# First weight block in halves, low parts in pairs of tiles, 30 fill matmuls at the start, GLA matmuls in another order

### What is the reference?

```python
def first_block(x, p, ...):
    h = rms_norm(x, norm_mix_w[i])
    proj = h @ w_in[i]                      # q_a, k_a, v_a, q_g, k_g, v_g, r_g, gate_lr
    y_a = chunked_band_attention(q_a, k_a, v_a, att_rel_bias[i])
    o_g = gated_linear_attention(q_g, k_g, v_g, log_a)        # GLA: 4 heads, chunks of 64
    y_g = rms_norm(o_g, gla_norm_w[i]) * jax.nn.silu(r_g)
    x = x + jnp.concatenate([y_a, y_g], axis=-1) @ w_out[i]
    ...                                     # feed-forward with a convolution, then p-gated sum

def gated_linear_attention(q, k, v, log_a):
    ...
    o_intra = jnp.einsum('bnhij,bnhjv->bnhiv', attn, vc)
    chunk_update = jnp.einsum('bnhjd,bnhjv->bnhdv', k_to_end, vc)
    ...                                     # scan: S = dec * S + upd, S_prev before each chunk
    o_inter = jnp.einsum('bnhid,bnhdv->bnhiv', q_dec, S_prev)
    o = o_intra + o_inter
```

### Which lines change?

Four things. ScalarE and VectorE split unit 0 in two halves of 1024 columns, and TensorE waits for the second half only ahead of its third tile. VectorE's `turn` begins its first two low parts once ScalarE has written two high parts (`tile_hi`), not all four. TensorE runs 13 float32 matmuls of `ones` by `ones` (128x128 each, result not used) ahead of the first transposes, 12 between the first and the second, and 5 behind the second. The GLA updates of chunks 0 and 1, which read rows 0 to 63 and 64 to 127, alternate head by head, and `gla_out` runs all four products inside the chunks first and then those with the states.

```diff
@@ -237,7 +237,8 @@
         x_in = [sem(f"x_in{n}") for n in range(NG)]
         mix_in, vec_in, bias_in = sem("mix_in"), sem("vec_in"), [sem("bias_in0"), sem("bias_in1")]
         cols_full, cols_done = sem("cols_full"), sem("cols_done")
-        turn_full, turn_hi, turned = sem("turn_full"), sem("turn_hi"), sem("turned")
+        turn_full, tile_hi, turn_hi, turned = sem("turn_full"), sem("tile_hi"), sem("turn_hi"), sem("turned")
+        first_hi, first_lo = sem("first_hi"), sem("first_lo")
         squared = sem("squared")
         vec_step, act_step, pool_step = sem("vec_step"), sem("act_step"), sem("pool_step")
         mean_done, r_done, diag_done, row_full, row_done = (
@@ -316,7 +317,8 @@
 
         for n in range(NG):
             then(n - 4, "turn_first", n)
-            then(n - 2, "turn_first_pe", n)
+            if n >= 2:
+                then(n - 2, "turn_first_pe", n)
             then(-1 + n // 2, "square_first", n)
         then(1, "norm_sums", 0)
         then(2, "norm_diag", 0)
@@ -477,6 +479,9 @@
         turns += [Turn(p_sb, 2, 0, DK - 2, None, (ple_in[1], 16))]
         turns += [Turn(xc(n), 4, 1, 4 * n, col_of("g_ple_2", n), (acc_free, GD2 + 1 + n)) for n in range(4)]
 
+        tiles_before = [sum(d.col is not None for d in turns[:t]) for t in range(len(turns))]
+        HALF = KU * N // 2
+
         def fours(v):
 
             return v.rearrange("p (f t) -> p f t", f=KU)
@@ -600,6 +605,10 @@
                 if u >= SPL:
                     act.wait_ge(unit_used, u - SPL + 1)
                 c = columns(u)
+                if u == 0:
+                    act.activation(w_hi[:, 0, 0:HALF], raw[:, 0, 0:HALF], ACT.Copy).then_inc(first_hi, 1)
+                    act.activation(w_hi[:, 0, HALF:], raw[:, 0, HALF:], ACT.Copy).then_inc(hi_done, 1)
+                    return
                 act.activation(w_hi[:, u % SPL, 0:c], raw[:, u % RAW, 0:c], ACT.Copy).then_inc(hi_done, 1)
 
             def split_at(i, u):
@@ -622,7 +631,7 @@
                 act.wait_ge(cols_done, 1)
                 for k in range(d.tiles):
                     step(ACT.Copy, act_hi[d.act][:, d.k0 + k, :], fours(half_of[d.half])[:, k, :],
-                         turn_hi if k == d.tiles - 1 else act_step, scale=d.col[:, k:k + 1])
+                         turn_hi if k == 3 else tile_hi if k == 1 else act_step, scale=d.col[:, k:k + 1])
 
             def square_pair(src, sums):
                 for m in range(M):
@@ -875,6 +884,14 @@
 
                 if u >= UNITS:
                     return
+                if u == 0:
+                    v.wait_ge(first_hi, 1)
+                    v.tensor_tensor(w_lo[:, 0, 0:HALF], raw[:, 0, 0:HALF], w_hi[:, 0, 0:HALF],
+                                    ALU.subtract).then_inc(first_lo, 1)
+                    v.wait_ge(hi_done, 1)
+                    v.tensor_tensor(w_lo[:, 0, HALF:], raw[:, 0, HALF:], w_hi[:, 0, HALF:],
+                                    ALU.subtract).then_inc(lo_done, 1)
+                    return
                 v.wait_ge(hi_done, u + 1)
                 c = columns(u)
                 v.tensor_tensor(w_lo[:, u % SPL, 0:c], raw[:, u % RAW, 0:c], w_hi[:, u % SPL, 0:c],
@@ -893,16 +910,20 @@
 
             def turn(t):
                 d = turns[t]
-                v.wait_ge(turn_hi, t + 1)
                 own.order()
                 lo, hi = act_lo[d.act], act_hi[d.act]
                 if d.col is None:
+                    v.wait_ge(turn_hi, t + 1)
                     at = slice(d.k0, d.k0 + d.tiles)
                     v.tensor_tensor(lo[:, at, :], aux01[:, 0:T * d.tiles].rearrange("p (f t) -> p f t", f=d.tiles),
                                     hi[:, at, :], ALU.subtract).then_inc(turned, 1)
                     did(turned)
                     return
                 for k in range(d.tiles):
+                    if k == 0:
+                        v.wait_ge(tile_hi, tiles_before[t] + 1)
+                    if k == 2:
+                        v.wait_ge(turn_hi, t + 1)
                     s = turned if k == d.tiles - 1 else vec_step
                     v.scalar_tensor_tensor(lo[:, d.k0 + k, :], fours(half_of[d.half])[:, k, :], d.col[:, k:k + 1],
                                            hi[:, d.k0 + k, :].bitcast(F32), ALU.mult, ALU.subtract).then_inc(s, 1)
@@ -1513,7 +1534,10 @@
                     pe.wait_ge(s, n)
                 if d.first and d.group >= 2:
                     pe.wait_ge(acc_free, d.group - 1)
-                pe.wait_ge(lo_done, u + 1)
+                if u:
+                    pe.wait_ge(lo_done, u + 1)
+                else:
+                    pe.wait_ge(first_lo, 1)
                 if u == UNITS - 1:
                     xh, xl = act_hi[d.act], act_lo[d.act]
                     for m in range(M):
@@ -1529,6 +1553,8 @@
                         mm.then_inc(last_half, 1)
                     return
                 for k in range(d.nk):
+                    if u == 0 and k == d.nk // 2:
+                        pe.wait_ge(lo_done, 1)
                     last = k == d.nk - 1
                     mm = products(d.act, d.k0 + k, k, u, d.flipped, d.group % 2,
                                   d.width, d.first and k == 0, d.last and last)
@@ -1543,6 +1569,11 @@
                         mm = pe.transpose(half_of[d.half][:, T * k + P * m:T * k + P * m + P],
                                           d.src[:, m, P * k:P * k + P], ident[:])
                 mm.then_inc(turn_full, 1)
+
+            def warm(count):
+
+                for _ in range(count):
+                    pe.matmul(acc[:, 1, 0, 0:P], ones[:], ones[:], start=True, stop=True)
 
             def tables():
 
@@ -1639,25 +1670,27 @@
                         mm = pe.transpose(aux[:, 2 + m, P * h:P * h + P], gla_k[:, h, c], ident[:])
                 mm.then_inc(at_full, 1)
 
-            def update(c, dst):
+            def update_head(c, dst, h):
                 rows = slice(CH * (c % 2), CH * (c % 2) + CH)
-                for h in range(GH):
-                    mm = pe.matmul(fours(dst)[:, h, :], k_end_nat[rows, c // 2, GDK * h:GDK * h + GDK],
-                                   gla_v[rows, c // 2, GDV * h:GDV * h + GDV], start=True, stop=True,
-                                   skip_group_check=True)
-                return mm
+                return pe.matmul(fours(dst)[:, h, :], k_end_nat[rows, c // 2, GDK * h:GDK * h + GDK],
+                                 gla_v[rows, c // 2, GDV * h:GDV * h + GDV], start=True, stop=True,
+                                 skip_group_check=True)
 
             def gla_update01():
                 pe.wait_ge(kend_copied, 1)
                 pe.wait_ge(acc_free, 11)
                 free("01", (state_first, 1))
                 free("23", (state_done, 4))
-                update(0, aux01)
-                update(1, aux23).then_inc(upd_full, 1)
+                for h in range(GH):
+                    update_head(0, aux01, h)
+                    mm = update_head(1, aux23, h)
+                mm.then_inc(upd_full, 1)
 
             def gla_update2():
                 free("01", (state_done, 8))
-                update(2, aux01).then_inc(upd_full, 1)
+                for h in range(GH):
+                    mm = update_head(2, aux01, h)
+                mm.then_inc(upd_full, 1)
 
             def gla_out(m):
                 dst, half = ((aux23, "23"), (aux01, "01"))[m]
@@ -1665,10 +1698,10 @@
                     pe.wait_ge(state_done, 4)
                 free(half, (og_sq, 4 * m + 4), (yg_done, 1))
                 for h in range(GH):
-                    e = slice(GDV * h, GDV * h + GDV)
+                    mm = pe.matmul(fours(dst)[:, h, :], gla_at[:, 2 * h + m, :], gla_v[:, m, GDV * h:GDV * h + GDV],
+                                   start=h % 2 == 0, stop=False, skip_group_check=True)
+                for h in range(GH):
                     o = fours(dst)[:, h, :]
-                    mm = pe.matmul(o, gla_at[:, 2 * h + m, :], gla_v[:, m, e], start=True, stop=False,
-                                   skip_group_check=True)
                     for c in (2 * m, 2 * m + 1):
                         if c:
                             rows = slice(CH * (c % 2), CH * (c % 2) + CH)
@@ -1804,6 +1837,12 @@
             pe.wait_ge(const_in, 16)
             pe.wait_ge(mix_in, 16)
             pe.transpose(aux[:, 2, 0:DK], vec_rows[0:DK, :], ident[0:DK, 0:DK]).then_inc(cols_full, 1)
+            pe.wait_ge(ones_done, 1)
+            warm(13)
+            turn(0)
+            warm(12)
+            turn(1)
+            warm(5)
             walk(lambda u: multiply(u) if u >= 0 else None, tasks, -SPL - 1, F1)
             ffn(0)
             walk(multiply, tasks, PL1, F2)
```

### Where does the old version spend its time?

The page is one execution under the profiler, slowest core; times in us unless marked ns, Lnnn a source line. Parts: engine busy times, 40 slices in busy tenths (PEclk is TensorE's granted clock), DMA queues, the critical chain, the costliest instruction groups (busy, mean ns, idle before and its releaser), DMA issues.

```text
span 2537.6 us, 29997 instructions
## 1 busy us (share of the span) xinstructions
PE 2521.5 (99%) x12124; PEld 2110.1 (83%) x12124; DVE 1481.1 (58%) x1242; ACT 1108.1 (44%) x1022; POOL 40.9 (2%) x56
## 2 busy tenths in 40 slices
PE   8999999999999999999999999999999999999999
PEld 8988778888888888888888888888888888888887
DVE  5556555566666556667676656554555555555565
ACT  4345434544444444456544433344333333333353
POOL 0000000000000000000000000000000000000000
PEclk9999999999999999999999999999999999999999
DMA  7555465555555555555655555655555556565553
GB/s 266 180 158 171 149 220 183 183 191 189 182 187 193 184 193 185 184 180 179 224 191 185 174 185 195 220 185 194 185 195 185 195 185 198 184 196 184 193 182 121
DMA packets 238100, 476.62 MB, mean 188 GB/s; under 512 B 9974, under 2 KB 10550, under 8 KB 237254
## 3 DMA queue, kind: packets, MB, share of 16 engines
q1 hardware_dynamic: 234390, 460.25, 54.7%
q0 software_dynamic: 3600, 15.25, 1.8%
q10 hardware_dynamic: 32, 0.01, 0.0%
HBM read 471.28 MB, written 4.19 MB: 187 GB/s over the span
## 4 chain that ended last, share of the span: by engine, by line
PE 99%; ACT 0%; DVE 0%; DMA 0%; issue 0%; SPq 0%; ACTq 0%; DVEq 0%
PE acc L1506 88%; PE acc L1499 6%; PE aux L1543 1%; PE aux L1735 1%; PE aux L1745 0%; PE aux L1606 0%; PE aux L1587 0%; PE aux L1685 0%; PE aux L1579 0%; PE aux L1578 0%; DMA mem<-in_x 0%; PE aux L1645 0%; PE aux L1670 0%; PE aux L1675 0%; PE aux L1696 0%; PE aux L1607 0%
## 5 line engine op out<-in xcount | busy, mean ns | idle before, releaser
L1506 PE MATMUL acc<-w_hi,act_hi 128*128 128x512 f32 x3292 | 1290.2, 392 | 0.0
L1506 PE MATMUL acc<-w_hi,act_lo 128*128 128x512 f32 x3292 | 1281.9, 389 | 0.0
L1506 PE MATMUL acc<-w_lo,act_hi 128*128 128x512 f32 x3292 | 1281.1, 389 | 0.0
L1506 PEld LDWEIGHTS acc<-w_hi,act_lo 128*128 128x128 f32 x3292 | 617.8, 188 | 129.4
L885 DVE TENSOR_TENSOR w_lo<-raw,w_hi 128x2048 fp32r<-128x2048 f32 x216 | 495.0, 2292 | 393.4 <-ACT w_hi L609 393.4
L1506 PEld LDWEIGHTS acc<-w_hi,act_hi 128*128 128x128 f32 x3292 | 618.1, 188 | 128.0 <-issue 2.6
L1506 PEld LDWEIGHTS acc<-w_lo,act_hi 128*128 128x128 f32 x3292 | 618.3, 188 | 125.5
L880 DVE TENSOR_TENSOR w_lo<-raw,w_hi 128x2048 fp32r<-128x2048 f32 (+2 forms) x225 | 504.6, 2244 | 362.5 <-ACT w_hi L603 361.9
L609 ACT ACTIVATE w_hi<-raw 128x2048 fp32r<-128x2048 f32 x216 | 414.2, 1918 | 687.5 <-PE acc L1506 687.5
L603 ACT ACTIVATE w_hi<-raw 128x2048 fp32r<-128x2048 f32 (+2 forms) x225 | 422.5, 1878 | 653.8 <-PE acc L1506 587.6
L1216 DVE TENSOR_TENSOR mem<-acc,mem 128x1024 f32<-128x1024 f32 x80 | 98.0, 1225 | 114.5 <-PE acc L1506 114.4
(11 more groups left out here) (162 smaller groups left out, 815.4 us busy)
## 6 DMA issues: line engine op xcount, KB each, us to landing
raw<-in_w_in SPq DMA_DIRECT2D x104, 1024.0 KB, 5.2
raw<-in_w_ffn_up SPq DMA_DIRECT2D x88, 1024.0 KB, 5.0
raw<-in_w_ffn_down SPq DMA_DIRECT2D x44, 1024.0 KB, 5.0
raw<-in_w_gate SPq DMA_DIRECT2D x44, 1024.0 KB, 5.2
raw<-in_w_up SPq DMA_DIRECT2D x44, 1024.0 KB, 5.1
raw<-in_w_down SPq DMA_DIRECT2D x44, 1024.0 KB, 5.0
raw<-in_w_ple_gate SPq DMA_DIRECT2D x32, 1024.0 KB, 5.1
raw<-in_w_out SPq DMA_DIRECT2D x16, 1024.0 KB, 5.1
```

Source lines behind the costliest of these rows:

```text
L1506: mm = pe.matmul(acc[:, s, m, 0:width], x[:, k, c], w, start=start and n == 0, stop=stop and n == 2, skip_group_check=True)
```

### What were the times without the change?

| | |
|---|---|
| time, median of 3 runs | 2539.59 us (2539.12 to 2539.74) |
| profiled execution: its own time | 2539.72 us |
| profiled execution: span from first to last instruction | 2537.6 us |
| TensorE matmul busy (PE) | 2521.5 us, 99% of the span, 12124 instructions |
| VectorE busy (DVE) | 1481.1 us, 58% |
| ScalarE busy (ACT) | 1108.1 us, 44% |
| chain of work that ended last, by engine | PE 99% |
| longest waits of PE: for x (two transposes) / for ident / for `w_lo` of unit 0 | 5.2 / 2.9 / 1.8 us |
| one `w_lo` pass of 128x2048 on VectorE (L885, mean) | 2.29 us |
| granted TensorE clock, mean | 1.000 |
| HBM traffic over the span | 187 GB/s |

### Did it help?

About level: a run takes 0.21% less time than it did.

The kernel after takes 2533.80 us (median of 13 runs, 2533.27 to 2534.72), the kernel before 2539.12 us (13 runs, 2538.46 to 2540.28): 5.3 us less, a ratio of 0.9979 with a 95% interval of 0.9970 to 0.9987. The forecast was 2534.2 us, in a range of 2532.2 to 2536.6.

The account below looks back on a forecast made before the run. TensorE was taken to bound the kernel, busy 2521.5 of 2537.6 us. Terms of -2.6 (start), -1.0 (updates) and -1.8 (output passes) summed to -5.4 us, so 2534.2 us, range 2532.2 to 2536.6.

Parts of the forecast that it names:

- -1.0 for the alternating updates: GLA part: 16 instructions of two updates take 2.9 us, 8 alone 1.9; interleaved on two row halves they should overlap.
- -0.9 in each of two output passes: GLA output passes of 4.71 us: six of eight changes of shape go, saving 0.9 us in each pass.
- Forecast -2.6: Start of the kernel: the gain taken for fills, halved block and pairs together, between -1.7 and -4.0 us.
- 24 slow products: Start: the first 24 products take 218 ns each, later ones 121 ns, so 2.3 us lost to the low rate.
- its slower case: Start: rate rises after about 5 us of filling; unit 0 starts 0.6 us late but at the high rate, -1.7 us.
- the fills hold back the first transposes: Start: 13 fills take 5.7 us at the low rate and hold back a transpose whose data is there at 6.21.
- the term from -1.7 to -4.0: Start: gain of -1.7 us if the rate rises after about 5 us of filling, -4.0 if sooner; taken as -2.6.
- the forecast's two cases: Unit 0's start: 0.6 us late if the rate rises after about 5 us of filling, near 12.4 us if sooner.
- the later pairs of low parts: Low parts behind the start: they are off TensorE's path and bring nothing.
- The other side: Start: low rate lasts through all 30 fills, unit 0 starts near 20 us, giving 2540.5 us; slower had chance 0.03.

Follow-up runs that it names:

- halves only: Kernel after without fills, new GLA order kept, unit 0 in halves, but VectorE's low parts wait for all four high parts; 2534.95 us, ratio 0.9984.
- pairs only: Kernel after without fills, new GLA order and paired low parts kept, but unit 0 split whole; 2536.39 us, ratio 0.9990.

### Why was the prediction right, and which step of it failed?

**Main cause.** The change took 5.3 us off (2539.12 to 2533.80). 3.2 us of that are the GLA matmuls in their new order: with it alone the kernel took 2536.07 us against 2539.27. The rest is that unit 0's operands are ready sooner, by the halved block and the paired low parts together: added to the GLA order without any fill, they brought 2536.07 down to 2533.49. The 30 fill matmuls gave nothing in this company: the kernel without them is 5.8 us under before, the one with them 5.3, and the ranges of the two overlap.

**What bounds the kernel.** The forecast said that TensorE is busy nearly all the time, so that each microsecond off its stream or off its first wait comes off the end. That held: when the transposes behind unit 1 start, and whether the 3.03 us of the GLA part are saved, give the times of seven profiled executions within 0.15 us.

**The GLA part.** Forecast: -1.0 for the alternating updates, -0.9 in each of two output passes, -2.8 in all. The traces have 0.96, 1.02 and 1.05, 3.03 in all. The updates of chunks 0 and 1 use rows 0 to 63 and 64 to 127; head by head in turn they take 1.93 us together, as one takes alone. In an output pass, 6 of 8 changes between the 128x128 and the 128x64 shape fell away for 1.02 us, 0.17 us for each in the mean. That it is not an overlap of the chunks is to be seen in pass 0, where only one chunk has a product with the states, so that nothing could overlap, and which gained as much as pass 1. The new order also takes apart the two products that add into the same output. That this isn't what was paid for is to be seen in pass 0 of before, behind the first stretch at 304.38 us:

```profile
304.90 0.65 PE L1675 MATMUL aux<-mem 128*64 128x256 f32 x2
305.48 0.70 PE L1670 MATMUL aux<-mem 128*128 128x256 f32 x2
306.10 0.65 PE L1675 MATMUL aux<-mem 128*64 128x256 f32 x2
```

From 304.90 to 305.48 us is 0.58 us, and the next stretch goes to another head's output; from 304.38 to 304.90 is 0.52 us, and the next adds to the same one. Two such instructions take 0.46 us inside a run of one shape (8 in 1.82 us), so a change costs whichever output comes next. The Trainium skill, TensorEngine Tiling (Array Packing), Key Properties, says "Mode switching requires drain". These two passes agree that a switch costs time, 0.17 us each; that the time goes into a drain no run here shows.

**The start as a whole.** Forecast -2.6, the trace has -2.93 at the transposes behind unit 1, of which 0.57 is the earlier first product and 2.37 the shorter unit 0. The kernel before had 24 slow products here, as the forecast counted. Part of this agreement is luck: with the GLA order alone, whose start is that of before, the profiled execution had only 16 slow products and a unit 0 of 7.40 us, not 8.20, and beside that one transposes 3 of the changed kernel begin only 1.9 us sooner (27.83 to 25.95).

**The step that failed: what the fills are worth.** The forecast took the low rate's cost in before, 24 slow products or 2.3 us, as a loss that the fills take away, and the halves and pairs as what merely has the operands ready in time (in its slower case it had unit 0 start "0.6 us late but at the high rate"). It weighed the fills only against the kernel before, and never asked how unit 0 would start with halves and pairs and no fills. The runs show another split. Without the fills unit 0 began at 11.88 us, not at 13.49, and took 6.91 us, not 5.83, so the fills bought 1.1 us of rate for 1.6 us of lateness. That the fills hold back the first transposes the forecast had said; what it costs is seen only beside this kernel. Transposes 0, those of the first quarter of x, began at 8.03 us and not at 5.81, so the first half of unit 0's low part was ready at 12.88 and not at 11.59, and the last five fills kept TensorE until 13.49. And the loss to the low rate was not fixed: once the operands were ready as transposes 1 ended, TensorE worked without a break from 10.26 us and the high rate came near 14.3 us, after 11 slow product starts, where before had 24. How many of the 13 fewer are owed to the closed gap, and how many to the moment's own variation, one profiled execution each does not show. On the kernel before, where unit 0 was late anyhow, the same fills gave 1.0 us (2539.27 to 2538.30), an interval that holds zero. The sum came out all the same, because it was a sum against before: fills, halves and pairs lie within one term of it, and a total does not tell which of them earned it.

**Where in its range the high rate comes.** The forecast spread the term from -1.7 to -4.0 by this. It came near 7.2 us, after 4.1 us of fills, and unit 0 started at 13.49, between the forecast's two cases. By the Trainium skill, TensorE: Matmul & The Clock Gate, Part 1, the point of the change varies with the run, by 0.5 us to either side. The traces agree that it varies, but over more: by their clock records TensorE had worked without a break for 3.6 us (the GLA order alone), 4.1 (after, and the kernel without fills), 4.3 (the fills alone), 4.5 (without the last five fills), 4.7 (halves only), 5.0 (pairs only) and 5.4 us (before) when it came. The first and the last of these kernels have the same start.

**The pairs.** The forecast said that the later pairs of low parts, those behind the first product, bring nothing. With all pairs but a whole block and no fills the kernel took 2536.39 us on one chip, with neither 2536.07 on another, so no gain anywhere. Behind the halved block the first pairs were worth more: 2534.95 us without any pairs, 2533.49 with them, again on two chips, where before took 2538.87 and 2539.27. 0.73 us of that is the earlier first product (12.61 to 11.88): VectorE began the first half of the low part at 11.25 us without the pairs and at 10.36 with them. That the other half is the closed gap of 0.54 us between transposes 1 and the products fits the two traces (slow products until 17.3 and until 14.3 us) but is only argued: one profiled execution each can't separate it from the run's own variation, which spread the times without the pairs over 2.5 us and with them over 1.4.

**The other side.** The forecast's strongest case for a slower kernel, the low rate through all 30 fills with 2540.5 us, did not come about: the rate rose in the first 13 of them.

### What carries over to other kernels?

Before filling an engine's idle time to raise its rate, ask what real work stands behind the fill and whether real work can close the gap instead: here 1.6 us of lateness paid for 1.1 us of rate, while a first block in halves and a chain cut into pairs gave the earlier start and, in one profiled execution, about half of the rate (6.91 us for unit 0, against 8.20 before and 5.83 with fills). On a TensorE that is never idle, look for runs of small matmuls that change their shape back and forth or that use one half of the rows after the other; putting like with like and halves in turn gave 3 us here, with all the work still done. Take parts of a change apart in combination: the pairs are worth nothing alone and 1.5 us behind the halves (1.9 by the distance from before on each of the two chips).

### What did the runs show of the hardware?

- Float32 matmuls of 64 rows each, on rows 0 to 63 and 64 to 127, ran fully in parallel when they alternated (16 instructions in 1.93 us, 8 alone in 1.93), and only for about half of that as two blocks of eight (2.89 us, where 3.86 would be no overlap).
- A change between the 128x128 and the 128x64 shape in float32 cost 0.17 us in the mean (six fewer gave 1.02 us in one pass and 1.05 in another).
- The view of the granted clock reads 1.00 in stretches in which products started 213 ns apart and in those at 120 ns. The trace has no clock record ahead of the rise, and its first one begins where the distance changes (19.46 us in before, 7.20 in after). At the start of a kernel the slow level has to be read from the distance between starts.
- An idle time of 1.2 us in front of unit 0 did not bring the low rate back (the fills alone on the kernel before).
- The same start, unchanged, left the low rate near 17.4 us in one execution and near 19.5 in another, and transposes 3 began 1.05 us apart. Kernels whose start differs by less than that need many runs.
